# Down products of a two-layer decoder step: weight blocks ordered by input tile, hidden tiles at every second tile of the buffer

**Trace summary.** The page is one execution under the profiler, slowest core; times in us unless marked ns, Lnnn a source line. Parts: engine busy times, 40 slices in busy tenths (PEclk is TensorE's granted clock), DMA queues, the critical chain, the costliest instruction groups (busy, mean ns, idle before and its releaser), DMA issues.

```text
span 2289.7 us, 43800 instructions
## 1 busy us (share of the span) xinstructions
PE 2274.0 (99%) x18824; PEld 2264.1 (99%) x18824; DVE 1596.8 (70%) x2395; ACT 1015.4 (44%) x1125; POOL 0.2 (0%) x4
## 2 busy tenths in 40 slices
PE   9999999999999999999999999999999999999997
PEld 8999999999999999999999999999999999999997
DVE  8987865766665666666779888666666665666666
ACT  6434754433444333443544356444333444343444
POOL 0000000000000000000000000000000000000000
PEclk9999999999999999999999999999999999999999
DMA  8656465555555555555565455555555555555543
GB/s 297 212 166 200 159 204 184 184 184 185 184 176 184 185 183 188 183 174 186 194 208 202 162 202 167 196 184 175 194 185 184 185 177 182 186 184 188 182 173 113
DMA packets 119233, 426.04 MB, mean 186 GB/s; under 512 B 15488, under 2 KB 15744, under 8 KB 119040
## 3 DMA queue, kind: packets, MB, share of 16 engines
q1 hardware_dynamic: 112704, 407.95, 53.0%
q10 hardware_dynamic: 6336, 15.29, 1.9%
HBM read 413.71 MB, written 9.48 MB: 185 GB/s over the span
## 4 chain that ended last, share of the span: by engine, by line
PE 98%; DVE 1%; DMA 0%; ACT 0%; issue 0%; DVEq 0%; ACTq 0%
PE bank L599 32%; PE bank L601 32%; PE bank L600 32%; PE bank L728 0%; PE bank L755 0%; DMA raw<-in_weights 0%; DVE xl L873 0%; PE bank L719 0%; DVE x L1314 0%; DVE wl L831 0%; DMA gains<-in_gains 0%; PE bank L684 0%; PE bank L697 0%; PE bank L746 0%; PE bank L675 0%
## 5 line engine op out<-in xcount | busy, mean ns | idle before, releaser
L276 ACT ACTIVATE wh<-raw 128x1024 fp32r<-128x1024 f32 x768 | 813.4, 1062 | 1208.7 <-PE bank L601 1195.0
L599 PE MATMUL bank<-xh,wh 128*128 128x264 f32 x4224 | 1201.7, 284 | 2.2 <-DVE wl L831 1.2
L601 PE MATMUL bank<-xh,wl 128*128 128x264 f32 x4224 | 1191.5, 282 | 0.0
L600 PE MATMUL bank<-xl,wh 128*128 128x264 f32 x4224 | 1189.3, 282 | 0.0
L831 DVE TENSOR_TENSOR wl<-raw,wh 128x1024 fp32r<-128x1024 f32 x768 | 915.8, 1219 | 13.5 <-ACT wh L276 6.7
L599 PEld LDWEIGHTS bank<-xh,wh 128*128 128x128 f32 x4224 | 792.8, 188 | 7.3 <-issue 3.6
L600 PEld LDWEIGHTS bank<-xl,wh 128*128 128x128 f32 x4224 | 794.8, 188 | 0.4
L601 PEld LDWEIGHTS bank<-xh,wl 128*128 128x128 f32 x4224 | 793.5, 188 | 0.0
L601 PE MATMUL bank<-mh,wl 128*128 128x264 f32 x1920 | 544.4, 284 | 0.0
L599 PE MATMUL bank<-mh,wh 128*128 128x264 f32 x1920 | 542.3, 282 | 0.0
L600 PE MATMUL bank<-ml,wh 128*128 128x264 f32 x1920 | 541.6, 282 | 0.0
(11 more groups left out here) (214 smaller groups left out, 668.2 us busy)
## 6 DMA issues: line engine op xcount, KB each, us to landing
raw<-in_weights SPq DMA_DIRECT2D x768, 512.0 KB, 4.2
s_own<-in_ret_state ACTq DMA_DIRECT2D x4, 512.0 KB, 3.5
k<-in_ret_state ACTq DMA_DIRECT2D x4, 512.0 KB, 4.6
out_new_ret_sample<-s_own ACTq DMA_DIRECT2D x4, 512.0 KB, 5.4
out_new_ret_sample<-k ACTq DMA_DIRECT2D x4, 512.0 KB, 5.1
x<-in_x_in SPq DMA_DIRECT2D x3, 528.0 KB, 7.8
dg<-in_ffn_state ACTq DMA_DIRECT2D x2, 528.0 KB, 3.3
out_new_ffn_sample<-dg ACTq DMA_DIRECT2D x2, 528.0 KB, 3.1
```

Of the source, the lines that this page charges most:

```text
L276: act.activation(blocks(wh, i), chunk_in(i), ACT.Copy).then_inc(hi_made, 1)
L599: pe.matmul(out, w_hi, rh, start=first, stop=False)
L600: pe.matmul(out, w_hi, rl, start=False, stop=False)
L601: return pe.matmul(out, w_lo, rh, start=False, stop=last)
```

**Old kernel.**

- time, median of 3 runs: 2291.42 us
- the profiled execution's own time: 2291.49 us
- its span: 2289.7 us
- granted TensorE clock, mean: 0.998 of full
- TensorE matmul busy: 2274.0 us, 99% of the span
- VectorE busy: 1596.8 us, 70%
- ScalarE busy: 1015.4 us, 44%
- DMA engines, weight queue: 53.0% of 16 engines' span

**Reference program.**

```python
    h2 = rmsnorm(x, g_ffn)                                  # D_MODEL = 2048
    gpre, new_conv_ffn = causal_dwconv(h2 @ w_ffn_gate, conv_ffn, w_conv_ffn)   # D_FF = 5632
    x = x + (jax.nn.silu(gpre) * (h2 @ w_ffn_up)) @ w_ffn_down
```

**Patch.** The four hidden tiles of a set are moved from adjacent tiles of `mh` and `ml` (0 to 3 and 4 to 7) to every second tile (5, 7, 9, 11 and 13, 15, 1, 3). The host lays the eight blocks of a down chunk out with the input tile outermost and the output tile innermost; before, the output tile was outermost. The order in which TensorE goes through the products (output tile, then input tile) is the same, so it now reads blocks 0, 2, 4, 6, 1, 3, 5, 7 of the chunk.

```diff
+HIDDEN_AT = ((5, 7, 9, 11), (13, 15, 1, 3))
...
-        def hidden(half):
-            return mh[:, 4 * half:4 * half + 4, :], ml[:, 4 * half:4 * half + 4, :]
+        def hidden(half, m):
+            t = HIDDEN_AT[half][m]
+            return mh[:, t, :], ml[:, t, :]
...
-                act.activation(hidden(half)[0][:, m, :], v[:, m, :], ACT.Copy).then_inc(S["h_hi"].sem, 1)
+                act.activation(hidden(half, m)[0], v[:, m, :], ACT.Copy).then_inc(S["h_hi"].sem, 1)
...
             def down(chunk, i, pair, half, before=None):
-                hh, hl = hidden(half)
                 for j in range(8):
                     pe.wait_ge(pair_empty.sem, pair + (j + 1))
                     pe.wait_ge(lo_made, chunk + (j + 1))
                     for b in range(8):
-                        kk = b % 4
-                        if j == 0 and b < 4 and before is not None:
+                        n, kk = divmod(b, 4)
+                        if j == 0 and n == 0 and before is not None:
                             before(kk)
-                        n = three(bank[:, 4 + 2 * (j % 2) + b // 4, 0:T], (i + j) % RING, b, hh[:, kk, :], hl[:, kk, :],
-                                  kk == 0, kk == 3)
-                    n.then_inc(chunk_used.sem, 1)
+                        last = three(bank[:, 4 + 2 * (j % 2) + n, 0:T], (i + j) % RING, 2 * kk + n, *hidden(half, kk),
+                                     kk == 0, kk == 3)
+                    last.then_inc(chunk_used.sem, 1)
...
-                    hh, hl = hidden(half)
-                    tt(hl[:, m, :], v[:, m, :], hh[:, m, :].bitcast(F32), ALU.subtract).then_inc(S["h_lo"].sem, 1)
+                    hh, hl = hidden(half, m)
+                    tt(hl, v[:, m, :], hh.bitcast(F32), ALU.subtract).then_inc(S["h_lo"].sem, 1)
...
             c = _chunks(np, w, first, count, rows)
+            if w.shape[0] == 4 * P:
+                c = c.reshape(-1, P, 2, 4, P).transpose(0, 1, 3, 2, 4).reshape(-1, P, CHUNK)
```

**Predicted.** TensorE, busy for 99% of the span, was taken to bound the kernel. Removing the down products' excess, 176 chunks x 0.024 us = 4.2 us, gave 2287.2 us; the forecast was 2287.5 us, range 2283 to 2293.

**Outcome.** About level: a run takes 0.17% more time than it did.

The changed kernel takes 2295.57 us (median of 19 runs, 2295.22 to 2295.79) against 2291.49 us for the kernel before beside it: ratio 1.0017, 95% interval 1.0011 to 1.0024. That is 4.1 us slower. The profiled execution spans 2293.8 us, at a mean granted clock of 0.998 as before.

A forecast was written before the change was run, and what follows sets the result against it.

The forecast's parts named there:

- likeliest class: Whole kernel: time within 0.2% of the kernel before, chance 0.46; faster by over 0.2% had 0.36, slower 0.18.
- Only the rate of matmuls can change: TensorE in down products: no wait, matmul count, shape or load changes, so only the rate at which matmuls follow one another.
- The excess of the down chunk is an effect of operand addresses: Down chunks cost 2.897 us against 2.873 in gate and up products; the 0.024 us more was read as due to addresses.
- the change gives another relation of addresses: Down products: the change gives weights and moving tiles in SBUF another relation of addresses; no size of its own.
- the down products come to the rate of the others: Down chunks fall to the gate and up products' rate: 4.2 us go, all on the path, giving 2287.2 us.
- 176 chunks x 0.024 us: Down products: the excess of all chunks, 4.2 us, goes; 2 us if only half of it is due to addresses.
- losing case: Down products: doubled strides make costly pairs more frequent, each chunk loses another 0.03 us, 5.3 us in all: 2296.7 us.

**Why the prediction was wrong.**

The prediction was 2287.5 us in a range of 2283 to 2293, built on a gain of 4.2 us; measured were 2295.57 us, a loss of 4.1 us. Its likeliest class, within 0.2% of the time before, holds the measured 0.17%, but by size alone: the sign is the other one.

**The main cause.** TensorE reads the moving tile of one matmul while it loads the weight block of the next, and the pace depends on how the two addresses lie to each other. With tiles of 1056 bytes and blocks of 544, their distance modulo 256 bytes is 32 times the tile number minus the block number; here it is counted in these steps, 0 to 7. (Distance 0 names the placement that the input, gate, up and output products have; the buffers' starts add a constant.) A chunk is eight weight blocks, 24 matmuls. Down chunks made to run at one constant distance, blocks read in sequence, took 2873 ns at distance 0, and 2887, 2993, 2940, 2913, 2903, 2940 and 2887 ns at 1 to 7, in one run. The kernel before had distance 0 for one output tile of each chunk and 4 for the other. The change put one at 5 and the other at 4, and made tile and block step by two. The twelve matmuls at distance 4 kept their time, 1452.5 ns before and 1453.3 after; the twelve that left distance 0 went from 1444 ns on average to 1467. A chunk went from 2896 to 2920 ns: 24 ns x 176 chunks = 4.2 us, and 4.1 us were measured. Two kernels with the same added work confirm that placement sets the pace: with each hidden tile kept in two copies, all at distance 0, the kernel took 2286.99 us, 0.9978 (0.9969 to 0.9987) of the kernel before; with the second copy 8 tiles away, at the old distances 0 and 4, it took 2291.08 us, 0.9997 (0.9987 to 1.0006).

**What held.** "Only the rate of matmuls can change": yes. TensorE's list of waits holds 2.8 us in all after the change, VectorE's busy time went from 1596.8 to 1596.7 us, and the gate and up chunks kept their 2873 ns. "The excess of the down chunk is an effect of operand addresses": yes, and the size was right too. With all distances at 0 the excess vanished, and the 176 chunks went from 509.66 to 505.71 us, 4.0 us against the 4.2 of the prediction. That kernel has the same PSUM banks and the same second wait in each chunk, so these are not part of the excess.

**The step that failed** is the one from "the change gives another relation of addresses" to "the down products come to the rate of the others". Nothing in the trace read beforehand said that the new relation was the good one. The diff gives the distance of every pair, and the trace of before already had one known price: whole products at distance 0 ran at 2873 ns per chunk. The change takes the only part of the down products that stood there away from it. Read out of the diff, that would have spoken against a gain. The term itself, 176 chunks x 0.024 us, came out with the wrong sign; that the loss is as large as the hoped-for gain, 24 ns per chunk both times, is chance. The prediction's losing case, 0.03 us more per chunk because of the doubled strides, was close to the 0.024 measured.

**Which half of the change.** Either alone: with the tiles moved and the old block order the kernel took 2295.82 us, with the new block order and adjacent tiles 2296.72 us. With the tiles moved alone, tiles step by two and blocks by one, so the distance runs through all eight values; the mean of the eight prices above is 2917 ns, and 2919 was measured on average. That agrees for the sum of a chunk and was not shown for single matmuls. What undid the loss was to keep tile and block in step at distance 0, and not a better start: with the change's order, eight starting tiles gave 2893 to 2940 ns per chunk.

**What stays open.** How much of the loss is due to distance 5 and how much to the step of two was not separated. At the constant distance 0, steps of two in tile and block cost 47 ns per chunk (2920 against 2873), so the prices above do not carry over to a stepped order; there the block loaded ahead also lies two places off and not one. Nor does one price per distance hold within the kernel before: the mean of the prices at 0 and 4 is 2893 ns, near the 2896 measured, but its matmuls at distance 0 alternated from chunk to chunk between the free pace and that of distance 4 (1436 and 1453 ns for twelve). Alternate chunks differ in their PSUM banks and in the ring place, which steps by 256 bytes modulo 512; with all distances at 0 neither cost anything, and their part here was not tested. The same addresses also ran at two rates: from tile 5 on, the changed kernel's first down product took 2940 ns per chunk and its later ones 2920. So a single price above may be off by some 20 ns; the 120 ns at distance 2 are clear of that. What in the reading of SBUF makes a distance dear was not found.

The Trainium skill, page "SBUF — State Buffer", section "A bandwidth-pool intuition that's wrong (but worth ruling out)", gives the weight load a second read port, independent of the moving operand's; its section "SBUF: two separate sides" says that TensorE never waits on anyone there. These runs do not bear that out for TensorE's own two reads: with nothing but the places of the moving tiles changed between blocks, a chunk of 24 matmuls took 2873 or 2993 ns. The measurement decides; whether it is a port, a bank or something else no run here shows.

**What to carry to other kernels.**

Where TensorE runs back to back and a stage of the same shapes is a per cent slower with no wait to blame, work out the distance in bytes between the moving tile and the weight block that is loaded beside it, and compare it with that of the fast stage. Let tile and block advance together, one place at a time, at the fast stage's distance, if need be with a second copy of the moving tile: here 88 more small operations on each of two engines that had room made the kernel 0.22% faster. Do not take "another address relation" for "a better one" before one product has been run at each distance.

**What the hardware showed that was not expected.**

- The address distance between a moving tile and the weight block loaded beside it moved TensorE's pace by 4.2%: 2993 against 2873 ns for 24 matmuls of 264 columns, at a mean granted clock of 0.998 and with 3.7 us of waits recorded in the whole run.
- The prices do not rise steadily with the distance: at a constant distance 0 is free, 1 and 7 cost 14 ns per chunk, 2 costs 120, and 6 as much as 3.
- The effect is hard to see in the page: the mean of the matmuls that read `mh` and the low weights, those of the down products and the output projection together, is 284 ns before and after. This is the line of the kernel after. Only distances between starts show the pace.

```profile
L604 PE MATMUL bank<-mh,wl 128*128 128x264 f32 x1920 | 545.9, 284 | 0.0
```
